# Unused tensors that move streamed tiles and weight slots within 512 bytes

## The diff under test

Unused tensors are declared between the tiles: 256 bytes ahead of `h_lo`, 256 ahead of `whi0`, 64 ahead of each of the three other weight slots, 352 more at `align_a`, and 256 ahead of `zv` and `a_lo`. (A float has 4 bytes; `[P, 64]` is 256 bytes in each partition.) Nothing reads or writes them. The tiles behind them are moved up by as much.

```diff
--- before.py
+++ after.py
@@ -140,10 +140,18 @@
 
 
         x = sb("x_sb", [P, KD, SEQ])
-        h_hi, h_lo = sb("h_hi", [P, KD, SEQ], F32R), sb("h_lo", [P, KD, SEQ], F32R)
+        h_hi = sb("h_hi", [P, KD, SEQ], F32R)
+        sb("align_l", [P, 64])
+        h_lo = sb("h_lo", [P, KD, SEQ], F32R)
         raw = [sb(f"raw{s}", [P, HALF, P]) for s in range(2)]
-        whi = [sb(f"whi{s}", [P, HALF, P], F32R) for s in range(2)]
-        wlo = [sb(f"wlo{s}", [P, HALF, P], F32R) for s in range(2)]
+        sb("align_w", [P, 64])
+        whi = [sb("whi0", [P, HALF, P], F32R)]
+        sb("align_w1", [P, 16])
+        whi.append(sb("whi1", [P, HALF, P], F32R))
+        sb("align_w2", [P, 16])
+        wlo = [sb("wlo0", [P, HALF, P], F32R)]
+        sb("align_w3", [P, 16])
+        wlo.append(sb("wlo1", [P, HALF, P], F32R))
         rstd = sb("rstd", [P, SEQ])
         with ExitStack() as before_ssq:
             gate_rows = before_ssq.enter_context(nc.sbuf_tensor("gate_rows", [P, SEQ], F32R))
@@ -163,7 +171,7 @@
         pc = sb("pc", [P, DEPTH, 2 * 2 * NF])
         pd = sb("pd", [P, DEPTH, N_PD])
         gate_par = sb("gate_par", [P, 2, DEPTH, GH])
-        sb("align_a", [P, 16])
+        sb("align_a", [P, 16 + 88])
 
 
         first_loaded, setup_loaded = sem("first_loaded"), sem("setup_loaded")
@@ -290,6 +298,7 @@
             kd2 = sb("kd", [P, NKV, SEQ], on=on)
             kd = [kd2[:, g, :] for g in range(NKV)]
             zk = sb("zk", [P, SEQ], on=on)
+            sb("align_z", [P, 64], on=on)
             zv = sb("zv", [P, SEQ], on=on)
             t1 = sb("t1", [P, SEQ], on=on)
             t2 = sb("t2", [P, SEQ], on=on)
@@ -317,6 +326,7 @@
 
         with ExitStack() as on:
             a_hi = sb("a_hi", [P, HALF, SEQ], F32R, on=on)
+            sb("align_o", [P, 64], on=on)
             a_lo = sb("a_lo", [P, HALF, SEQ], F32R, on=on)
             pad = [sb(f"pad{s}", [P, SEQ + 2], on=on) for s in range(2)]
             cv = [sb(f"cv{s}", [P, SEQ], on=on) for s in range(2)]
```

## What the kernel has to compute

```python
h = rms_norm(x, attn_norm_g[i])
proj = h @ w_in[i]
...
x = x + merged @ w_o[i]
h = rms_norm(x, ffn_norm_g[i]) @ w_up[i]
h = depthwise_conv(h, conv_w[i], conv_b[i])
gate, up = jnp.split(h, 2, axis=-1)
x = x + (jax.nn.silu(gate) * up) @ w_down[i]
```

## The kernel as it stood

| what | before |
|---|---|
| time, median of 3 | 2535.23 us (2533.97 to 2535.82) |
| span of the profiled execution | 2531.3 us |
| TensorE matmul busy | 2480.5 us (98%), 12752 matmuls |
| TensorE weight load busy | 1976.6 us (78%) |
| VectorE busy | 1538.7 us (61%) |
| ScalarE busy | 1103.5 us (44%) |
| GpSimd busy | 229.8 us (9%) |
| granted TensorE clock, mean | 1.000 |
| DMA | 82 GB/s over the span, mostly weights |

### Profiler output for the unedited kernel

One profiled execution on the slowest core, in us unless ns is written; L12 is line 12 of the kernel. 1 busy time (PEld: TensorE's weight loads), 2 busy tenths in 40 slices (PEclk: granted clock), 3 DMA queues, 4 the chain that ended last, 5 costly groups with the idle time before them and its releaser, 6 DMA issues.

```text
span 2531.3 us, 36456 instructions
## 1 busy us (share of the span) xinstructions
PE 2480.5 (98%) x12752; PEld 1976.6 (78%) x12752; DVE 1538.7 (61%) x1998; ACT 1103.5 (44%) x1629; POOL 229.8 (9%) x185
## 2 busy tenths in 40 slices
PE   7999999999999999999999999999999999999998
PEld 6768888887668888887678778888776787788886
DVE  5766755756666746746986554344479865543444
ACT  4655433435654424433485443132334854432323
POOL 1010000000000000004212020000152120200000
PEclk9999999999999999999999999999999999999999
DMA  4203333333113333333220223333222202233333
GB/s 138 75 17 92 92 108 90 93 104 93 59 34 100 96 103 91 100 95 94 59 75 11 67 83 100 90 99 96 79 76 58 76 11 67 83 102 90 99 95 96
DMA packets 384450, 207.99 MB, mean 82 GB/s; under 512 B 9850, under 2 KB 380484, under 8 KB 384340
## 3 DMA queue, kind: packets, MB, share of 16 engines
q1 hardware_dynamic: 381284, 202.79, 27.7%
q0 software_dynamic: 2144, 3.00, 0.5%
q10 hardware_dynamic: 912, 0.77, 0.1%
HBM read 205.27 MB, written 2.10 MB: 82 GB/s over the span
## 4 chain that ended last, share of the span: by engine, by line
PE 86%; DVE 6%; ACT 3%; POOL 2%; issue 2%; DMA 0%; DVEq 0%; SPq 0%; ACTq 0%; POOLq 0%
PE ps L704 63%; PE ps L723 6%; POOL probs L663 2%; PE ps L989 2%; DVE yc L2749 1%; DVE wlo L2300 1%; PE ps L1167 1%; PE ps L1315 1%; ACT whi L1574 1%; PE ps L1049 1%; PE ps L1051 1%; PE ps L1050 1%; PE ps L1145 1%; PE ps L1438 1%; PE ps L1436 1%
## 5 line engine op out<-in xcount | busy, mean ns | idle before, releaser
L1574 ACT ACTIVATE whi<-raw 128x1024 fp32r<-128x1024 f32 (+1 forms) x354 | 395.8, 1118 | 970.1 <-PE ps L704 826.5
L704 PE MATMUL ps<-h_hi,whi 128*128 128x512 f32 x1920 | 760.0, 396 | 2.3 <-DVE za L2643 1.7
L704 PE MATMUL ps<-h_lo,whi 128*128 128x512 f32 x1920 | 748.1, 390 | 0.0
L704 PE MATMUL ps<-h_hi,wlo 128*128 128x512 f32 x1920 | 513.4, 389 | 0.0
L2300 DVE TENSOR_TENSOR wlo<-raw,whi 128x1024 fp32r<-128x1024 f32 (+1 forms) x354 | 466.1, 1318 | 60.8 <-ACT whi L1574 59.8
L704 PEld LDWEIGHTS ps<-h_hi,whi 128*128 128x128 f32 x1920 | 360.6, 188 | 84.0 <-ACT whi L1574 4.4
L704 PEld LDWEIGHTS ps<-h_lo,whi 128*128 128x128 f32 x1920 | 360.7, 188 | 77.8 <-issue 4.3
L704 PEld LDWEIGHTS ps<-h_hi,wlo 128*128 128x128 f32 x1920 | 360.5, 188 | 74.8
L704 PE MATMUL ps<-a_hi,whi 128*128 128x512 f32 x592 | 230.4, 389 | 0.0
L704 PE MATMUL ps<-a_lo,whi 128*128 128x512 f32 x592 | 230.4, 389 | 0.0
L3078 DVE TENSOR_TENSOR cv<-ps,rstd 128x512 f32<-128x512 f32 x80 | 55.3, 692 | 228.6 <-PE ps L704 228.6
(11 more groups left out here) (436 smaller groups left out, 3414.8 us busy)
## 6 DMA issues: line engine op xcount, KB each, us to landing
raw<-in_w_up SPq DMA_DIRECT2D x128, 512.0 KB, 3.8
raw<-in_w_down SPq DMA_DIRECT2D x64, 704.0 KB, 4.6
raw<-in_w_in SPq DMA_DIRECT2D x82, 512.0 KB, 3.8
raw<-in_w_gate SPq DMA_DIRECT2D x40, 512.0 KB, 3.8
raw<-in_w_o SPq DMA_DIRECT2D x16, 512.0 KB, 3.7
raw<-in_w_out SPq DMA_DIRECT2D x16, 512.0 KB, 3.7
xs<-in_x SPq DMA_DIRECT2D x2, 1024.0 KB, 6.6
raw<-in_w_gate SPq DMA_DIRECT2D x8, 256.0 KB, 2.8
```

The costliest lines, as they stand in the source:

```text
L704: return pe.matmul(ps[:, ACC[s], :], w[s][:, k, :], r[:, k, :], start=start, stop=stop)
L1574: act.activation(whi[s][:, 0:kt, :], raw[s][:, 0:kt, :], ACT.Copy).then_inc(w_hi_ready.sem, 1)
```

## Timing with the edit

New time over old: 1.0153, so slower.

The kernel became slower: 2573.38 us (median of 4 runs, 2573.02 to 2573.88) against 2534.77 us for the kernel before (median of 4 runs, 2533.97 to 2535.82); the ratio is 1.0153, with a 95% interval of 1.0141 to 1.0165. The profiled execution has a span of 2571.2 us, 39.9 us more than before.

What follows compares the result with a forecast made beforehand. The prediction took TensorE's matmul spacing on the weight-product line to bound the kernel. It expected a zero difference from 2535.2 us, give or take a few us, and forecast 2534 us, 8 times in 10 between 2505 and 2551.

Steps and rivals of the forecast that it cites:

- within 0.2%: Whole kernel: the case that the time stays within 0.2% of the kernel before, 2535.2 us; chance 0.50.
- TensorE's spacing sets the end: Line issuing the weight products: 63% of the span, hardly any waiting; only matmul spacing or a later tile moves the time.
- The 13.4 ns above a pass of 512 columns: Weight products: 226.7 ns spacing against 213.3 ns; if a clash at equal places, 7,536 products give back 101 us (2434 us).
- The spacing will stay: TensorE's matmuls: products of whi, wlo, h_hi and h_lo all alike, as under a fixed cost; difference of zero expected.
- A stretch of eight starts with 230 ns each: Product line elsewhere, same tiles and addresses: eight in 1.84 us, so something besides the addresses moves the spacing.
- h_hi and whi0 still share a place after the change: Streamed tile h_hi and weight slot whi0: both still start at 0 after the change; counted against a gain.
- The strongest way to the other side: Tiles starting at 32 or 64 bytes: read or written less smoothly, 2 ns more on each of 7,536 products, 2550 us.

## Afterwards

### Why the prediction was wrong

The prediction was 2534 us with a range of 2505 to 2551 us and "within 0.2%" as the likeliest case; 2573.4 us was measured, 38.6 us more than the kernel before.

The main cause: while a matmul streams its 512 columns, TensorE loads the weights of the next one, and the start of the next follows after 226.7 ns when the streamed tile and the tile of the loaded weights start at the same place modulo 256 bytes, and mostly after 231 to 235 ns when they do not. The weight tiles are whi and wlo, with two slots each; h_hi, h_lo, a_hi and a_lo are streamed. Before, all of them shared one place. The change left that only to one of four weight slots, whi0, and there only while h_hi or h_lo streams. With all tiles moved by 64 bytes together the kernel took 2533.7 us, as before; with only the four slots moved by 64 bytes it took 2586.1 us. So what costs the time is the distance between the two tiles, and not the place of one. Why the distance matters was not shown. Of the 39.8 us by which the distances between matmul starts grew in the trace of the changed kernel, 39.3 us are on products of these tiles, 34.1 us of them on the product line, the one line of the program that issues 7,536 of these products.

Point by point:

- *TensorE's spacing sets the end, and only it or a late tile can move the time.* Right. TensorE's waits hardly changed (2.1 us of idle time ahead of the first products after, 2.3 us before), and the loss is all in the spacing.
- *The 13.4 ns above a pass of 512 columns might be a clash of reads at equal places, worth 101 us if the change cured it.* This was weighed as a gain and has the wrong sign. Equal places are the best that any of the kernels showed: with all tiles at one place the spacing is 226.7 ns at either of the two places that were tried, and none of the distances that were tried was faster. What the 13.4 ns are remains open.
- *The spacing will stay, because it is a fixed cost per matmul.* This is the step that failed. It was read from the likeness of all products in the trace before: whi, wlo, h_hi and h_lo all at 226.7 ns. But in that kernel all of these tiles start at the same place, so the trace held no second distance to compare, and likeness could not tell a fixed cost from one that depends on distance. A stretch of eight starts with 230 ns each, on the same tiles, was counted as a sign that something besides the addresses moves the spacing. That is so, but it is only how the product line starts behind a matmul of another line: in the trace before, all 341 distances of 231 ns or more lie among the first ten matmuls after such a one, and the other 6,700 are 226.7 ns in the mean. It said nothing of what a distance between tiles would do. In place of a difference of zero, the spacing of the product line grew by 4.5 ns a product, 34.1 us in all.
- *h_hi and whi0 still share a place after the change.* Right, and it was the best clue: the products that load whi0 while h_hi or h_lo streams kept 227 ns, while those of whi1 went to 233 ns. The prediction counted it against a gain; these were the ones saved from the loss.
- *The strongest way to the other side: tiles at 32 or 64 bytes are read less smoothly, 2 ns more per product, 2550 us.* The direction was right, the mechanism wrong, and the size too small. The 64 bytes cost nothing when every tile has them. The 32 bytes were not given to every tile, but they are not needed for the loss either: the product line's a products (those that stream a_hi or a_lo) lost 11.8 us with a_hi and a_lo 32 and 288 bytes off and the slots in place, and 11.8 us with a_hi and a_lo in place and the slots 64 bytes off. In the changed kernel the product line lost 34.1 us over 7,536 products, 4.5 ns each, and products of the same operands on other lines, which the sum left out, lost 5.2 us more.

The two parts of the change do not add up: with the slots spread alone the kernel took 2570.0 us, 36.3 us more than before; with the streamed tiles moved alone 2550.0 us, 16.3 us more; with both 38.6 us more. On the product line's a products, 8.5 us and 11.8 us alone became 11.5 us together. That fits the cause: a product pays when its two tiles stand apart, and moving both apart charges it once.

The Trainium skill, "TensorE: Matmul & The Clock Gate", section "Step-by-step: what each phase is for", says that "Loading the next tile's weights doesn't steal SBUF read bandwidth from the running matmul", since the two have read ports of their own. By that rule the change would have cost nothing, as was forecast. The measurement decides: with the weights loaded from a slot 64 bytes off, the running matmul's spacing is 233 ns in place of 226.7 ns, though a load still takes 188 ns and runs at the same time.

### What to carry to other kernels

Where matmuls follow one another without a gap and each loads new weights, look at the start addresses of the streamed tile and of the weight tile together: in this kernel the same place modulo 256 bytes is worth about 6 ns of 233 on each float32r matmul of 512 columns. Padding that spreads tiles "to avoid conflicts" is a guess until a kernel with a second distance has been run; a trace in which all tiles share one place cannot tell. The test is cheap: one unused tensor ahead of the weight slots, and the starts of consecutive matmuls, sorted by what streams and what is loaded next.

### What the runs showed of the hardware

- The loss is regular, not random. In the changed kernel, ten distances in a row with whi1 loaded are 233 ns each, while ScalarE's and VectorE's instructions come and go beside them. TensorE's granted clock was 1.000 before and 0.999 after, the 2.4 GHz level in both, so the clock does not explain 227 against 233 ns within one kernel.
- Distances of 64, 128 and 192 bytes cost the h products about the same, 232 or 233 ns in the median of each, and 32 bytes between a_hi and whi0 costs 233 ns; it is not a slope that grows with the distance. Distances under 32 bytes were not tried, and neither was another type than float32r.
- The spacing needs some matmuls to settle. In the kernel before, every distance of 231 ns or more on the product line lies among the first ten matmuls after one of another line; in the changed kernel, a unit from whi0 begins with 229, 232 and 231 ns and only then keeps 227.
- Why two reads at the same place modulo 256 go better together was not shown. The modulo rests on one distance, 256 bytes, which costs nothing. Some matmuls at a change from one slot to another take other values (226 to 241 ns in the changed kernel), as if the two reads kept a phase between them; that is a reading, not a finding.
